# Two-layer hybrid backbone on 8 cores: the mLSTM head group in another arrangement

**Profiler page.** One profiled execution on the slowest core, in us unless ns is written; L12 is line 12 of the kernel. 1 busy time (PEld: TensorE's weight loads), 2 busy tenths in 40 slices (PEclk: granted clock), 3 DMA queues, 4 the chain that ended last, 5 costly groups with the idle time before them and its releaser, 6 DMA issues.

```text
span 1943.6 us, 26301 instructions; the slowest of 8 cores (1920.0 to 1943.6 us)
## 1 busy us (share of the span) xinstructions
PE 1687.5 (87%) x9181; PEld 847.9 (44%) x9324; DVE 682.9 (35%) x1255; ACT 605.4 (31%) x1043; POOL 264.2 (14%) x387
## 2 busy tenths in 40 slices
PE   5799999875877999999999999986586798999997
PEld 2344444664422344444444444465442234444443
DVE  2221112267655244212122211226855524322213
ACT  1321103333446624211042110333244552431102
POOL 1000101021320040000000100102232004000000
PEclk9899999878888799999999999988788869999999
DMA  9869765200340258555358874510034025634333
GB/s 195 161 104 157 128 116 95 44 7 7 90 76 1 44 92 147 98 101 108 67 98 144 156 131 82 89 36 7 7 90 74 1 44 94 124 56 75 67 64 98
DMA packets 45721, 163.85 MB, mean 84 GB/s; under 512 B 5587, under 2 KB 15864, under 8 KB 35994
## 3 DMA queue, kind: packets, MB, share of 16 engines
q0 software_dynamic: 30432, 143.80, 43.2%
q1 hardware_dynamic: 15162, 18.37, 3.0%
HBM read 296.48 MB, written 9.45 MB: 157 GB/s over the span
## 4 chain that ended last, share of the span: by engine, by line
PE 77%; ACT 7%; issue 6%; DVE 5%; DMA 3%; POOLq 1%; POOL 0%; ACTq 0%; DVEq 0%; SPq 0%
PE pp L741 16%; PE pp L723 15%; PE pp L725 15%; PE pp L822 6%; PE pp L1697 3%; PE pp L1896 3%; PE pp L1974 2%; ACT sb_arena L1756 2%; PE pp L1676 2%; PE pp L1160 2%; PE pp L816 2%; PE pp L1673 2%; PE pp L1161 2%; DMA sb_slot<-wo 2%; PE pp L571 1%
## 5 line engine op out<-in xcount | busy, mean ns | idle before, releaser
L723 PE MATMUL pp<-sb_hT,sb_slot 128*128 128x512 bf16 x1365 | 333.9, 384 | 24.7 <-ACT sb_hT L647 22.2
L725 PE MATMUL pp<-sb_hT,sb_slot 128*128 128x512 bf16 x1380 | 334.6, 383 | 1.5
L741 PE MATMUL pp<-sb_arena,sb_slot 128*128 128x512 bf16 x1376 | 304.1, 379 | 6.6 <-DVE sb_arena L776 4.8
L776 DVE TENSOR_TENSOR sb_arena<-sb_arena,pp 128x512 bf16<-128x512 f32 x176 | 120.7, 688 | 510.9 <-ACT sb_arena L762 510.9
L762 ACT ACTIVATE sb_arena<-pp 128x512 f32<-128x512 f32 x176 | 104.7, 597 | 485.7 <-PE pp L725 485.6
L723 PEld LDWEIGHTS pp<-sb_hT,sb_slot 128*128 128x128 bf16 x1408 | 135.9, 98 | 185.8 <-issue 30.4
L725 PEld LDWEIGHTS pp<-sb_hT,sb_slot 128*128 128x128 bf16 x1408 | 139.4, 99 | 171.1 <-issue 8.9
L741 PEld LDWEIGHTS pp<-sb_arena,sb_slot 128*128 128x128 bf16 x1408 | 136.8, 98 | 168.6 <-issue 5.5
L701 DVE SCALAR_TENSOR_TENSOR sb_xT<-pp,sb_Gcoef,sb_xT 128x512 f32<-128x512 f32 x96 | 71.2, 750 | 263.2 <-PE pp L741 232.2
L627 ACT ACTIVATE sb_sqb<-sb_xT 128x512 bf16<-128x512 f32 x112 | 64.9, 621 | 309.8 <-DVE sb_xT L701 299.0
L822 PE MATMUL pp<-sb_hT,sb_slot 128*128 128x512 bf16 x497 | 128.6, 409 | 19.3 <-DVE sb_f32s L1379 12.4
(11 more groups left out here) (212 smaller groups left out, 1937.2 us busy)
## 6 DMA issues: line engine op xcount, KB each, us to landing
sb_slot<-gu POOLq DMA_DIRECT2D x44, 1024.0 KB, 10.1
sb_arena<-w_ada POOLq DMA_DIRECT2D x72, 512.0 KB, 13.0
sb_slot<-dn POOLq DMA_DIRECT2D x32, 704.0 KB, 6.5
sb_slot<-dftF POOLq DMA_DIRECT2D x8, 1024.0 KB, 14.0
sb_slot<-dftG POOLq DMA_DIRECT2D x8, 1024.0 KB, 9.7
sb_xT<-xT SPq DMA_DIRECT2D x8, 512.0 KB, 28.3
sb_slot<-win POOLq DMA_DIRECT2D x4, 1024.0 KB, 7.6
sb_slot<-wo POOLq DMA_DIRECT2D x4, 1024.0 KB, 15.8
```

The lines of the kernel that those rows point to most:

```text
L723: pe.matmul(pg[:], lhsT=s3[:, k, jj * 128:(jj + 1) * 128], rhs=g.hT[:, k, CH(c)], start=k == 0, stop=k == 7)
L725: i_ = pe.matmul(pu[:], lhsT=s3[:, k, 256 + jj * 128:256 + (jj + 1) * 128], rhs=g.hT[:, k, CH(c)], start=k == 0, stop=k == 7)
L741: i_ = pe.matmul(g.ps[(o + 2) % 6][:], lhsT=s3[:, j, :], rhs=g.aT[:, j, CH(c)], start=j == 0, stop=j == NFF - 1)
L776: dve.tensor_tensor(out=g.aT[:, 2 * i + jj, CH(c)], in0=g.sg[:, u % 3, :], in1=g.ps[2 * (u % 3) + 1][:], op=ALU.mult).then_inc(s["ff_a"])
```

**Old kernel.**

- median of 3 runs: 1945.36 us (1944.32 to 1993.52)
- profiled execution, its own time: 1944.72 us
- its span (core 6, the slowest): 1943.6 us; other cores from 1920.0
- busy share: TensorE 87%, its weight loads 44%, VectorE 35%, ScalarE 31%, GpSimd 14%
- DMA: mean 84 GB/s
- mLSTM of layer 0: 334.4 to about 496.9 us of the span

**Computes.**

```
ig, fg = gates(u @ w);  lf = log_sigmoid(fg);  b = cumsum(lf, inside a chunk)
D[t,s]  = b[t] - b[s] + ig[s]   for s not after t, else -inf
s       = (q k^T) * exp(D)
num     = s v + exp(b) * (q C);   den = sum(s) + exp(b) * (q n)
h       = num / max(|den|, 1)                      # per token and head
C, n    = exp(btot) * (C, n) + sum_s exp(btot - b[s] + ig[s]) k[s] (v[s], 1)
hs      = h_forward + reverse(h_backward)
y       = hs * rsqrt(mean(hs^2)) * g * sigmoid(o)
```

**Patch.** What it does, part by part:

- Gates. The 16 gate columns are no longer behind o, but 64 products of 16 columns over all 8 tiles, ahead of the second half's units; prefix sums in three fp32 products over all tiles at once; maxima of both directions together (8 + 8 small fp32 products), between tiles 5 and 6.
- Log weights as three bf16 parts (value, rest, rest of the rest) of the 16 numbers per token, transposed in bf16 (`pe_mlstm_parts`) and kept as a matrix `pcT` of 64 rows by 1024 tokens. In the loop, `pe_bc` makes the log weights of both directions out of it: per half y of the heads a product of the identity with a mask (128 rows), a product of 64 rows whose moving operand is one column repeated 128 times, and four of 64 rows whose stationary operand is one column repeated.
- q is multiplied by exp(b) ahead of the product with the state (`pe_mlstm_w`, `act_mlstm_w`, `dve_mlstm_qw`, `pool_qw`; 8 units of 512, four in the projections, four in passes 0 to 3), so that state part and score part add up in one PSUM bank.
- Both directions in each instruction: one exponential and one multiplication of 128x1024 per pass, one state update of two instructions of 128x260, one divisor and one division for both. Scores are products of 64 rows instead of 128. The state's own layout is [128, 260] for both directions; two states in turn.
- sigmoid(o) as exp, ln, exp, on ScalarE.
- The tail goes pair by pair (a pair is two tiles that a pass finishes): GpSimd adds the directions (`pool_ha`) and multiplies by the reciprocal root (`pool_rm`), ScalarE squares, VectorE reduces and multiplies by sigmoid(o) (`dve_ya`), TensorE transposes (`pe_tp`). Pairs 0 and 1 stand in passes 6 and 7, pairs 2 and 3 among the first units of the attention projections.
- The barrier is gone; single waits take its place (in `pe_proj`, `act_proj`, `dve_proj` and `sp_proj`). D1 and D2 are issued when the loop begins. In `pool_proj` the `ld_at` transfers stand earlier (the last in unit 7). Stores of the mLSTM's results: 5 per layer instead of 10.
- Constants: a bf16 mask and a selector matrix, two more loads at the start; smaller tables for the rest.

The core of the diff (lines that only name an engine, or wait for the engine's own last write, are left out without a mark):

```diff
 def pe_mlstm_proj(g, l):
...
+    pe.wait_ge(s["nm_h"], 2 * nn * 8 + 8)
+    pe_mlstm_f(g, l, 0)
+    pe_norm(g, nn, 1)
+    pe.wait_ge(*landed(g, l, "A2"))
+    for t in range(4):
+        pe_mlstm_t(g, l, t)
+    pe.wait_ge(s["nm_h"], (2 * nn + 1) * 8 + 8)
+    pe.wait_ge(s["mod_g"], 6 * l + 6)
     for t in range(8):
+        x = win_tok(g, pe, slot3(g, l, "A2"), 512, 16, t, g.ps[7], t * 16)
+    x.then_inc(s["ml_gp"])
+    pe_mlstm_f(g, l, 1)
+    pe_mlstm_sums(g, l)
+    pe_mlstm_t(g, l, 4)
+    pe_mlstm_t(g, l, 5)
+    pe_mlstm_stab(g, l)
+    pe_mlstm_parts(g, l)
+    pe_mlstm_t(g, l, 6)
+    for u in range(2):
+        pe_mlstm_w(g, l, u)
+    pe_mlstm_t(g, l, 7)
+    for u in range(2, 4):
+        pe_mlstm_w(g, l, u)
...
+def act_mlstm_t(g, l, t):
+    act.wait_ge(s["ml_tk"], 8 * l + t + 1)
+    act.activation(out=m.ktok[:, t, :], in_=g.ps[2 + 2 * (t % 2)][:, 0:256], func=AF.Copy).then_inc(s["ml_kt"])
+    if t >= 2:
+        act.wait_ge(s["ml_go"], 8 * l + t - 1)
+    x, n = m.sgf[:, t % 2, :], 24 * l + 3 * t
+    act.activation(out=x, in_=g.ps[3 + 2 * (t % 2)][:, 0:256], func=AF.Exp, scale=-1.0).then_inc(s["ml_sg"])
+    act.wait_ge(s["ml_sg"], n + 1)
+    act.activation(out=x, in_=x, func=AF.Ln, bias=1.0).then_inc(s["ml_sg"])
+    act.wait_ge(s["ml_sg"], n + 2)
+    act.activation(out=x, in_=x, func=AF.Exp, scale=-1.0).then_inc(s["ml_sg"])
...
+    part = [m.parts.rearrange("p i (x n) -> p i x n", x=2)[:, :, :, 8 * a:8 * a + 8] for a in range(3)]
+    dve.tensor_copy(out=part[0], in_=m.X).then_inc(s["ml_pc"])
+    dve.tensor_tensor(out=m.R, in0=m.X, in1=part[0], op=ALU.subtract).then_inc(s["ml_pc"])
+    dve.tensor_copy(out=part[1], in_=m.R).then_inc(s["ml_pc"])
+    dve.tensor_tensor(out=part[2], in0=m.R, in1=part[1], op=ALU.subtract).then_inc(s["ml_pc"])
...
+def pool_rm(g, l, p):
+    pool.wait_ge(s["ml_rn"], 8 * l + 2 * p + 2)
+    for x in range(2):
+        i = pool.tensor_tensor(out=v4(m.sq1[:, x, :]), in0=v4(m.hf[:, (3 - p, 4 + p)[x], :]),
+                               in1=m.ss[:, p, 4 * x:4 * x + 4].unsqueeze(2).to_broadcast([128, 4, 64]), op=ALU.mult)
+    i.then_inc(s["ml_rm"])
...
+def pe_bc(g, l, i):
+    pe.wait_ge(*((s["ml_we"], 8 * l + 4) if i == 0 else (s["ml_ee"], 8 * l + i)))
+    for y in range(2):
+        pb = g.ps[y]
+        pe.matmul(pb.rearrange("p (d j n) -> p d j n", d=2, j=2), lhsT=k["ident_bf"][:],
+                  rhs=k["maskb"][:].unsqueeze(2).to_broadcast([128, 2, 2, 128]), start=True, stop=False)
+        pe.matmul(v4(pb), lhsT=m.pcT[:, TK(i)], rhs=k["selc"][0:64, 8 + y:16:2].unsqueeze(2).to_broadcast([64, 4, 128]),
+                  start=False, stop=False)
+        for n in range(4):
+            x = pe.matmul(pb[:, TK(n)], lhsT=k["selc"][0:64, 2 * n + y:2 * n + y + 1].to_broadcast([64, 128]), rhs=m.pcT[:, TK(i)],
+                          start=False, stop=n == 3)
+    x.then_inc(s["ml_bc"])
...
+def pe_sc(g, l, i):
...
+    for n in range(4):
+        t = tile_at(n // 2, i)
+        for y in range(2):
+            rows = slice(64 * y, 64 * y + 64)
+            x = pe.matmul(g.ps[2 + y][:, TK(n)], lhsT=m.ak[rows, n % 2, TK(t)], rhs=m.aqT[rows, n % 2, TK(t)], start=True, stop=True)
+            if n == 3:
+                x.then_inc(s["ml_sp"])
...
+def pe_out(g, l, i):
+    pe.wait_ge(s["ml_cb"], 16 * l + 2 * i + 2)
+    pe.wait_ge(*((s["ml_qw0"], 4 * l + 4) if i < 4 else (s["ml_qw1"], 4 * l + 4)))
+    if i:
+        pe.wait_ge(s["ml_nd"], 8 * l + i)
+    for dr in range(2):
+        for j in range(2):
+            pe.matmul(out_bank(g, dr, i)[:, j * 130:j * 130 + 130].rearrange("p (a b) -> p a b", a=2), lhsT=m.qw[:, dr, j, TK(tile_at(dr, i))],
+                      rhs=k["Cb"][:, dr * 2 + j, :, 0:65], start=j == 0, stop=False)
+    pe.wait_ge(s["ml_at"], 8 * l + i + 1)
+    for dr in range(2):
+        for h in range(4):
+            x = pe.matmul(out_bank(g, dr, i)[:, h * 65:h * 65 + 65], lhsT=m.AT[:, h % 2, 2 * dr + h // 2, :], rhs=m.vaug[:, tile_at(dr, i), h, 0:65],
+                          start=False, stop=h == 3)
+    x.then_inc(s["ml_ip"])
...
+def act_ee(g, l, i):
+    act.wait_ge(s["ml_bc"], 8 * l + i + 1)
+    if i:
+        act.wait_ge(s["ml_at"], 8 * l + i)
+    act.activation(out=m.E, in_=g.pp[0][:], func=AF.Exp).then_inc(s["ml_ee"])
...
+def dve_at(g, l, i):
+    dve.wait_ge(s["ml_sp"], 16 * l + 2 * i + 2)
+    dve.wait_ge(s["ml_ee"], 8 * l + i + 1)
+    if i:
+        dve.wait_ge(s["ml_ip"], 8 * l + i)
+    dve.tensor_tensor(out=m.AT.rearrange("p a b c -> p (a b c)"), in0=g.pp[1][:], in1=m.E, op=ALU.mult).then_inc(s["ml_at"])
...
+def dve_state(g, l, i):
...
+    C, D = v4(m.C[:, i % 2, :]), v4(m.C[:, (i + 1) % 2, :])
+    dve.tensor_tensor(out=D, in0=C, in1=m.dec[:, i, :].unsqueeze(2).to_broadcast([128, 4, 65]), op=ALU.mult).then_inc(g.vc.up())
+    dve.wait_ge(s["ml_kv"], 8 * l + i + 1)
+    dve.tensor_tensor(out=D, in0=D, in1=v4(g.ps[6][:, 0:260]), op=ALU.add).then_inc(s["ml_cc"])
...
+def dve_out(g, l, i):
+    pv = g.pp[2][:].rearrange("p (a n) -> p a n", a=2)[:, :, 0:260].rearrange("p a (h n) -> p a h n", h=4)
+    dve.wait_ge(s["ml_ip"], 8 * l + i + 1)
+    dve.tensor_scalar(out=m.dsm[:, 0], in0=pv[:, :, :, 64], scalar1=-1.0, scalar2=1.0, op0=ALU.mult, op1=ALU.max).then_inc(g.vc.up())
+    dve.tensor_tensor(out=m.dsm[:, 0], in0=m.dsm[:, 0], in1=pv[:, :, :, 64], op=ALU.max).then_inc(g.vc.up())
+    dve.reciprocal(out=m.dsm[:, 1], in_=m.dsm[:, 0]).then_inc(g.vc.up())
+    if i > 4:
+        dve.wait_ge(s["ml_ha"], 4 * l + i - 4)
+    to = m.hf[:, pair_at(i), :] if i < 4 else m.h64
+    dve.tensor_tensor(out=to.rearrange("p a (h n) -> p a h n", h=4), in0=pv[:, :, :, 0:64],
+                      in1=m.dsm[:, 1].unsqueeze(3).to_broadcast([128, 2, 4, 64]), op=ALU.mult).then_inc(s["ml_nd"])
...
 def pe_mlstm(g, l):
     pe_mlstm_proj(g, l)
+    pe_kv(g, l, 0)
+    pe_bc(g, l, 0)
+    pe_sc(g, l, 0)
+    pe_mlstm_scl(g, l)
     for i in range(8):
         if i < 7:
+            pe_bc(g, l, i + 1)
+        pe_out(g, l, i)
+        if i < 7:
+            pe_sc(g, l, i + 1)
+            pe_kv(g, l, i + 1)
+        if i < 4:
+            pe_mlstm_w(g, l, 4 + i)
+        if i in (6, 7):
+            pe_tp(g, l, i - 6)
...
 def dve_mlstm(g, l):
     dve_mlstm_proj(g, l)
+    dve_mlstm_es(g, l)
+    for i in range(8):
+        dve_at(g, l, i)
+        if i == 0:
+            dve_mlstm_scl(g, l)
+        dve_state(g, l, i)
+        if i in (6, 7):
+            dve_ya(g, l, i - 6)
+        dve_out(g, l, i)
+        if i in (5, 6, 7):
+            dve_ss(g, l, i - 5)
...
+def pool_mlstm(g, l):
+    pool_mlstm_proj(g, l)
+    pool_kw(g, l, 0)
+    pool_load(g, l, "D1")
+    pool_load(g, l, "D2")
+    if l:
+        g.nc.gpsimd.wait_ge(g.s["st_o"], 16 * stores_before(l, 0))
     for i in range(8):
         if i < 7:
+            pool_kw(g, l, i + 1)
+        if i < 4:
+            pool_qw(g, l, 4 + i)
+        if i in (6, 7):
+            pool_rm(g, l, i - 6)
+        if i >= 4:
+            pool_ha(g, l, i)
+        if i % 2:
+            pool_snap(g, l, i // 2)
...
 def pe_proj(g, l):
     pe, s = g.nc.tensor, g.s
-    if l == 0:
-        pe.wait_ge(s["ld_kb"], 32)
-    pe.wait_ge(s["k_rope"], 2 * l + 2)
     for n in range(14):
         if n < 12:
             pe_proj_f(g, l, n)
+        if n == 0:
+            pe_tp(g, l, 2)
+        if n == 2:
+            pe.wait_ge(s["k_rope"], 2 * l + 2)
+            pe.wait_ge(s["ml_nd"], 8 * l + 8)
         if n >= 2:
             pe_proj_rope(g, l, n - 2)
+        if n == 3:
+            pe_tp(g, l, 3)
         if 4 <= n < 12:
             pe_proj_v(g, l, n - 4)
...
 def act_proj(g, l):
...
     for n in range(14):
+        if n == 0:
+            act_rn(g, l, 2)
         if n < 12:
             act_proj_raw(g, l, n)
+        if n == 0:
+            act_sqh(g, l, 3)
+            act_y(g, l, 2)
+        if n == 1:
+            act_rn(g, l, 3)
+        if n == 3:
+            act_y(g, l, 3)
...
 def dve_proj(g, l):
...
+    dve_ya(g, l, 2)
+    dve_ss(g, l, 3)
+    dve_ya(g, l, 3)
...
 def pool_proj(g, l):
     pool, s, a, d = g.nc.gpsimd, g.s, g.a, g.d
+    pool_rm(g, l, 2)
+    pool_rm(g, l, 3)
     pool.wait_ge(s["ld_cs"], 16 * (l + 1))
     for n in range(12):
         glob, gi, ti, c = item(n)
...
-        if n == 10:
+        if n == 7:
             pool.dma_start(out=a.ks[:, 0:256], in_=d["skT"][l]).then_inc(s["ld_at"], 16)
...
 def sp_proj(g, l):
     sp, s, a, d = g.nc.sync, g.s, g.a, g.d
+    sp.wait_ge(s["ml_go"], 8 * l + 8)
+    sp.wait_ge(s["ml_pt"], l + 1)
+    sp.wait_ge(s["ml_st"], 2 * l + 2)
+    sp.wait_ge(s["ml_qw0"], 4 * l + 4)
+    sp.wait_ge(s["ml_qw1"], 4 * l + 4)
     sp.dma_start(out=a.cs, in_=d["ropeCS"]).then_inc(s["ld_cs"], 16)
```

More of the change, by code:

```diff
@@ L1005, in pool_mlstm_proj @@
+    dve_mlstm_t(g, l, 6)
+    for u in range(2):
+        dve_mlstm_qw(g, l, u)
+    dve_mlstm_t(g, l, 7)
+    for u in range(2, 4):
+        dve_mlstm_qw(g, l, u)
 def pool_mlstm_proj(g, l):
@@ L1283, in pool_mlstm_tail @@
```

(1 more changed line is left out.)

978 lines of the change are left out of this document (453 added, 525 removed).

**Forecast.** TensorE, busy 87%, leads, so gains lie where it idles around the two mLSTMs; in their loop it and VectorE wait for each other. Saving 63.3 in layer 0 and 67.1 in layer 1, 130.4 together, gives 1815.0 us; range 1785 to 1858.

**After the run.** The kernel now needs 6.5% less time.

| | before | after |
|---|---|---|
| median | 1944.84 us (4 runs, 1940.5 to 1993.52) | 1817.63 us (4 runs, 1815.49 to 1818.46) |
| span of the profiled execution | 1943.6 us, core 6 | 1816.6 us, core 5 |
| TensorE, VectorE, ScalarE, GpSimd busy | 87, 35, 31, 14% | 91, 34, 33, 15% |

The ratio is 0.9351, with a 95% interval of 0.9333 to 0.937: 6.5% faster, 127 us of span.

The account below looks back on a forecast made before the run.

Parts of the forecast that it names:

- A: Projections and gates until the first scores are weighted, layer 0: 77.2 to 58 us, most gate work beside products.
- B: Loop up to the last multiplication of scores, layer 0: 61.9 to 40.9 us, at 4.6 us for an ordinary pass.
- at the full clock TensorE is hidden under VectorE: Loop pass: TensorE's 3.2 us at 2.4 GHz lies under VectorE's 3.9, so VectorE sets the pass.
- the first rival: Loop: TensorE sets the pass at 1.2 GHz, 6.1 us instead of 4.6; 24 us more, 1839; chance 0.17.
- the term: Loop pass: 0.45 us added for the share of passes at the lower clock, lower where TensorE idles more.
- the chain of the norm: Pass 6 of the loop: VectorE waits for GpSimd's product with the reciprocal root, making the pass 7.8 us.
- The block of VectorE by GpSimd: Loop: decay multiplication waits for a whole GpSimd instruction, 1.3 us each; 1832, chance 0.12; the forecast itself included 0.25 per pass.
- The change of rows: Loop: TensorE changes between 128 and 64 rows about 8 times a pass, at most 0.11 us each at 1.2 GHz, 0.05 at 2.4.
- C: Tail and barrier behind the loop, layer 0: 23.4 to 3.4 us, with pair 2's transposes waiting behind the first projection unit.
- D: Attention projections, layer 0: 41.6 to 42.1 us, 0.5 more for the transposes of two pairs.
- E: Until the attention's first exponential, layer 0: 7.4 to 3.8 us, skT in time and the last cast of v ending it.
- Slower than before: Loop's log weights: repeated-column operands read far more slowly than plain ones; 1945 and up, say 1960; chance 0.02.

Follow-up runs that it names:

- Run 6: The changed kernel with gate products, sums, maxima and parts behind all eight projection tiles again, new instructions kept: ratio 0.9434, span 1832.1 us.
- run 4: The changed kernel with log weights and scores of pass 0 before the first state product, and pair 2's sigmoid multiplication before the memsets: 0.9305, span 1804.5 us.
- run 2: The changed kernel without the two mask products in the log weights: ratio 0.9304, span 1804.2 us.
- run 3: The changed kernel with the state's decay multiplication moved from VectorE to ScalarE, as four activations: ratio 0.9357, span 1816.4 us.
- run 9: The changed kernel with exponential, weighting, state update, divisor and division of a pass split into two halves each: ratio 0.9403, span 1823.9 us.
- run 1: The changed kernel with 20 extra products of 512 columns in TensorE's wait ahead of the loop: ratio 0.9314, span 1810.4 us.
- run 12: The changed kernel with log weights on 128 rows, the upper 64 being zeros, same columns: ratio 0.9287, span 1802.2 us.
- Run 7: The changed kernel with pairs 2 and 3 finished ahead of the attention projections and the barrier back between them: ratio 0.9459, span 1836.9 us.
- Run 5: The changed kernel with the pool_proj transfers in their old units again, skT in unit 10: ratio 0.9413, span 1830.6 us.

**Why the prediction was right, and where it wasn't.**

The time, 1817.6 against 1815.0, was hit because the misses of the stages were small and partly cancelled; the account of the loop's pass was wrong. A part of the hit is luck: the sum had 130.4 to be saved, the stages gave 122.7, and 4.3 of the missing 7.7 came from code that didn't change and that the sum didn't speak of.

*A (mechanism and sum right, its halves off in opposite directions).* 56.3 against 58. No table load stands between tiles, and the chain behind the last tile (sigmoid, weighting of k) is what TensorE waits for, 4.5 us. The products ahead of the loop took 47.0 instead of 50.6; most of that is the 64 gate products, 1.8 instead of 4.0 (at half the pace they would be 4.3, not the 5 of the prediction). The chain behind them took 9.3 instead of 7.4, partly as GpSimd's two weightings of k took 2.13 beside VectorE instead of 1.2. Run 6 shows that the place of the gates is worth 5 to 8 of the 21 that A lost; run 4 that 1.3 of the wait came from the order of two steps.

*B (step wrong, size near).* The step was "at the full clock TensorE is hidden under VectorE", with 4.6 for a pass at VectorE's 3.9 and small additions. VectorE's own numbers were right: 1.21 for 1024 columns (predicted 1.23), 3.97 busy per pass (3.9). The clock was not: 0.45 was put on for a share of passes at the lower one, and on the slowest core all of them were there (on the others the first four or more), as the first rival had it. Runs 2, 3 and 9 show that TensorE sets the pass there; run 1 shows one at the higher clock, 4.10. What failed is the reason that the term had: it took the lower clock to come with idling alone. The trace of before had a sign against that, in the windowed attention, where matmuls on 64 and on 128 rows take turns:

```profile
652.00:680.00 28.00, 27.78 (x88) 8.68 (x88) 4.21 (x9) 15.76 (x20) 0.00 (x0) 0.50 0.00 1
```

TensorE is busy in 27.78 of 28.00 us there, at 0.50. The prediction read these rows for the price of a change of rows, and not for their clock. The price of the first rival, 24 us, was too high: with 5.63 instead of 6.1, and passes 6 and 7 set by the chain of the norm (7.14 against the 7.8 predicted), it came to 9.

*The block of VectorE by GpSimd* is there, 1.27 against 0.42 alone, in passes 1 to 4; the 0.25 per pass that was put on for it lies under TensorE. The Trainium skill (page "SBUF — State Buffer", section "SBUF: two separate sides") has the loser of the shared port wait for the whole of the other's instruction. The trace agrees nearly: the decay begun 0.17 behind GpSimd's 1.16 ends 0.28 behind it, where a wait for all of it would make 0.42, its own length.

*The change of rows* cost the 0.11 that was predicted for the lower clock: 0.54 against 0.43 (and 0.41 in run 12). The Trainium skill (page "TensorEngine Tiling (Array Packing)", section "Key Properties") has TensorE drained there, which agrees in kind. At the higher clock it is 0.10 (0.32 from one product to the next in run 1, 0.22 in run 12), not the 0.05 of the prediction; as VectorE sets the pass there, that costs little. What the sum lacked is not this price, but the clock at which the loop's products run.

*C (mechanism right, one term missing).* The wait is behind the first unit, for the multiplication by sigmoid, as predicted. The chain had 5.2 us in it and took 6.5: the rotary gain and two memsets of 1.34 each stood ahead on VectorE, and were not in the sum. Run 7 shows that the single waits are no barrier.

*D (right).* 41.7 against 42.1.

*E (right).* The last cast of v ends it, as named; it took 2.50 instead of 1.42 beside GpSimd. Run 5 shows the other order.

*Slower than before* had a chance of 0.02 on account of the repeated-column operands. They are read like others: L1233, whose moving operand is one, has 0.40 to the next start, no more than the 0.43 of 512 columns at 1.2 GHz, and the first weight load of L1236, whose stationary operand is one, takes 0.11, where others take 0.10.

**What to carry to other kernels.**

An engine that idles less by the profile can still be slower: look at the granted clock of the stretch, before and after, ahead of counting columns, and take the lower clock as the case to be excluded where products wait, or where, as here, half of the columns are on 64 rows. Look at it on all cores, not on the slowest alone. When two engines' shares of a pass are near each other, cost both at both clocks. And of each chain that ends behind a stage, list every instruction that stands ahead on the queue, memsets included.

**What was not expected of the hardware.**

- TensorE stayed at a granted clock of 0.50 through 28 us in which the profile has it busy 28.11 of 28.16 us (392.06 to 420.22 in the changed kernel, core 5), with products on 64 rows in a little over half of the columns. On the other seven cores it came back to 1.00 late in the loop. With zeros on 64 more rows in the log weights, and so four changes of rows fewer per pass, it was at 1.00 by the first weighting.
- Warmed ahead, the same products ran at 1.00 into the third pass, in which time TensorE waited for GpSimd, and then at 0.50, though TensorE was busy again all of the time (18.27 of 18.27 us), until 421.4.
